# A two-block transformer on one core: ScalarE rounds the gained operand behind each product unit, and attention turns its probabilities a step later

### Which function is being tuned?

```python
D_MODEL, SEQ = 2048, 256
def first_block(x, mem, ...):          # mixer, attention over a memory, MLP
    h = h + hybrid_mixer(rms_norm(h, norm_mix), w_in, ...)          # ends in @ w_out
    h = h + memory_cross_attention(rms_norm(h, norm_cross), rms_norm(mem, mem_norm), wq, wk, wv, wo, ...)
    return h + sqrelu_mlp(rms_norm(h, norm_mlp), w_up, w_down)

def second_block(h, mem, ...):         # a pooling layer, then a sparse-attention layer
    h = pool_layer(h, mem, norm_g[0], a_w_in, a_w_pool, ...)
    shared = nsa_shared_kv(h, kv_norm_g, w_kv, cmp_pe, cmp_w1, cmp_w2, positions)
    h = nsa_layer(h, mem, positions, norm_g[1], b_w_in, ..., shared)
    return rmsnorm(h, final_g)

def rmsnorm(x, g):
    return x * lax.rsqrt(jnp.mean(x * x, axis=-1, keepdims=True) + 1e-6) * g
def memory_attention(q, mem, mem_g, w_mem_kv):     # 4 heads, 256 keys
    kv = (rmsnorm(mem, mem_g) @ w_mem_kv).reshape(b, m, 2, 4, 128)
    p = jax.nn.softmax(jnp.einsum('bshd,bmhd->bhsm', q, kv[:, :, 0]), axis=-1)
    return jnp.einsum('bhsm,bmhd->bshd', p, kv[:, :, 1])
# nsa_attention: 12 heads, each the gated sum of three such softmax branches under masks
```

### Which lines change?

ScalarE takes over the high parts of the gained operand: a copy of `hT` with the gain as scale, two tiles behind each unit of the residual product's last block, in the same loop in which it makes the weights' high parts and squares `hT`. VectorE waits for a new semaphore and makes the low parts only. The same is done for the operand of the last layer, beside `win_v`. In `cross_out`, whose product is short, four tiles are made at a time. At the other three ends the last residual group is now added before the squares are folded. In every attention the probabilities of item n-3 are turned and the values of item n-4 weighed at step n, so each attention has one step more, over which the same units are spread.

```diff
+        LAG = 3
             def attend_step(which, n):
                 if n < end:
                     scores(n)
-                if first <= n - 2 < end:
-                    turn_probs(n - 2)
-                if first <= n - 3 < end:
-                    weigh_values(n - 3)
+                if first <= n - LAG < end:
+                    turn_probs(n - LAG)
+                if first <= n - LAG - 1 < end:
+                    weigh_values(n - LAG - 1)
             def attend(which, units=(), trail=()):
-                for n, beside in enumerate(side_by_side(units, len(which) + 3)):
+                for n, beside in enumerate(side_by_side(units, len(which) + LAG + 1)):
...
+            def square(c, squares):
+                act.activation(squares[:, c * 1024:c * 1024 + 1024], flat_h(4 * c), ACT.Square).then_inc(norm_squares, 1)
+
+            def h_high_parts(slot, cols, t0, n):
+                for t in range(t0, t0 + n):
+                    last = act.activation(x_high[:, t, :], hT[:, t, :], ACT.Copy,
+                                          scale=gains[:, slot, cols.start + t:cols.start + t + 1])
+                last.then_inc(h_high, 1)
+
+            def norm_turn(name, slot, cols, squares=scratch, freed=0):
+                g = PLAN[name]
+                high_parts(name, but_last=True)
+                for u in range(8):
+                    high(1)
+                    if u == 0:
+                        act.wait_ge(evacuated, g.g0 + 3)
+                    if 0 <= u - freed < 6:
+                        h_high_parts(slot, cols, 2 * (u - freed), 2)
+                    if u in (1, 3, 5):
+                        square(u // 2, squares)
+                high(TURN_UNITS)
+                act.wait_ge(evacuated, g.g0 + 4)
+                square(3, squares)
+                h_high_parts(slot, cols, 12, 4)
...
-            high_parts("mix_out")
-            norm_squared("mix_out", pair_tile(16, 16))
+            norm_turn("mix_out", 0, G_CROSS, pair_tile(16, 16))
...
-            high_parts("cross_out")
-            norm_squared("cross_out")
+            g = PLAN["cross_out"].g0
+            high_parts("cross_out", but_last=True)
+            for u in range(8):
+                high(1)
+                if u in (3, 5, 7):
+                    c = u // 2 - 1
+                    act.wait_ge(evacuated, g + c + 1)
+                    if c < 2:
+                        h_high_parts(0, G_MLP, 4 * c, 4)
+                    square(c, scratch)
+            h_high_parts(0, G_MLP, 8, 4)
+            high(TURN_UNITS)
+            act.wait_ge(evacuated, g + 4)
+            square(3, scratch)
+            h_high_parts(0, G_MLP, 12, 4)
...
-            norm_squared("down3")
+            norm_turn("down3", 0, G_2A)
...
-            norm_squared("out0")
+            norm_turn("out0", 1, G_KV, freed=2)
...
-            for name in ("sel_v", "win_k", "win_v"):
+            for name in ("sel_v", "win_k"):
                 high_parts(name)
+            for u in range(8):
+                high(1)
+                h_high_parts(0, G_2B, 2 * u, 2)
...
-            def gained(slot, cols, t0, n):
-                tiles_ = range(t0, t0 + n)
-                for t in tiles_:
-                    last = dve.tensor_scalar(x_high[:, t, :], hT[:, t, :],
-                                             gains[:, slot, cols.start + t:cols.start + t + 1], None, ALU.mult)
-                then(last)
-                for t in tiles_:
+            def h_low_parts(slot, cols, t0, n):
+                highs[0] += 1
+                dve.wait_ge(h_high, highs[0])
+                for t in range(t0, t0 + n):
                     last = dve.scalar_tensor_tensor(out=x_low[:, t, :], in0=hT[:, t, :],
                                                     scalar=gains[:, slot, cols.start + t:cols.start + t + 1],
                                                     in1=x_high[:, t, :], op0=ALU.mult, op1=ALU.subtract)
...
-                dve.wait_ge(evacuated, g.g0 + 3)
-                for c in range(4):
-                    if c == 3:
-                        fold_three(squares)
-                        residual_group(name, 3)
-                        dve.wait_ge(evacuated, g.g0 + 4)
-                    for q in range(2):
-                        if free_after:
-                            dve.wait_ge(units_used, free_after(2 * c + q))
-                        last = gained(slot, cols, 4 * c + 2 * q, 2)
-                    last.then_inc(x_ready, 1)
+                for p in range(6):
+                    last = h_low_parts(slot, cols, 2 * p, 2)
+                    if p % 2:
+                        last.then_inc(x_ready, 1)
+                residual_group(name, 3)
+                fold_three(squares)
+                h_low_parts(slot, cols, 12, 4).then_inc(x_ready, 1)
                 fold_last(squares)
```

More of the change, by code:

```diff
@@ L164, in build_program @@
         x_ready = sem("x_ready")
+        h_high = sem("h_high")
         out_ready = sem("out_ready")
@@ L1178, in high, with high_parts @@
                 made[0] += count
-            def high_parts(name, root=None):
+            def high_parts(name, root=None, but_last=False):
                 g = PLAN[name]
@@ L1195, in high_parts @@
                     high(8 * max(turns, 0))
-                if turns >= 0:
+                if turns >= 0 and not but_last:
                     high(8)
@@ L1207, in flat_h @@
                 return hT[:, t:t + 4, :].rearrange("p a t -> p (a t)")
-            def norm_squared(name, squares=scratch):
-                for c in range(4):
-                    if c == 3:
[L1213 to L1216, removed]
+            def square(c, squares):
[20 more added lines that the diff above has]
+                h_high_parts(slot, cols, 12, 4)
             def root(columns=False):
@@ L1313, in attend @@
                 first, end = which[0], which[-1] + 1
-                for k, beside in enumerate(side_by_side(units, len(which) + 3)):
+                for k, beside in enumerate(side_by_side(units, len(which) + LAG + 1)):
                     n = first + k
@@ L1318, in attend @@
                         exps(n)
-                    if first <= n - 2 < end:
-                        keep_turned(n - 2)
+                    if first <= n - LAG < end:
+                        keep_turned(n - LAG)
                     if n == SILU_STEP:
@@ L1404, in _ @@
             high(TRAIL)
-            high_parts("cross_out")
-            norm_squared("cross_out")
+            g = PLAN["cross_out"].g0
[13 more added lines that the diff above has]
+            h_high_parts(0, G_MLP, 12, 4)
             for part in range(4):
                 high_parts(f"up{part}", None if part else root)
-                high_parts(f"down{part}")
-            norm_squared("down3")
+                if part < 3:
+                    high_parts(f"down{part}")
+            norm_turn("down3", 0, G_2A)
             high_parts("pool_qm", root)
@@ L1431, in _ @@
             high_parts("pool_mix")
-            high_parts("out0")
-            norm_squared("out0")
+            norm_turn("out0", 1, G_KV, freed=2)
             high_parts("cmp_kv", lambda: root(columns=True))
@@ L1603, in _ @@
             normed = [0]
-            def gained(slot, cols, t0, n):
-                tiles_ = range(t0, t0 + n)
-                for t in tiles_:
-                    last = dve.tensor_scalar(x_high[:, t, :], hT[:, t, :],
-                                             gains[:, slot, cols.start + t:cols.start + t + 1], None, ALU.mult)
-                then(last)
-                for t in tiles_:
+            highs = [0]
+            def h_low_parts(slot, cols, t0, n):
+                highs[0] += 1
+                dve.wait_ge(h_high, highs[0])
+                for t in range(t0, t0 + n):
                     last = dve.scalar_tensor_tensor(out=x_low[:, t, :], in0=hT[:, t, :],
@@ L1634, in fold, with residual_and_operand @@
                 fold_last(squares)
[L1636 to L1641, removed]
+            def residual_and_operand(name, slot, cols, squares=scratch):
                 g = PLAN[name]
@@ L1781, in attend @@
                         normalise(n - 1)
-                    if first <= n - 3 < end:
-                        keep_out(n - 3)
+                    if first <= n - LAG - 1 < end:
+                        keep_out(n - LAG - 1)
                 dve.wait_ge(out_kept, outs_before[end])
@@ L1982, in _ @@
                 split_tile_group(16 + 4 * c, c, 4)
-            residual_and_operand("mix_out", 0, G_CROSS, behind("mix_out"), pair_tile(16, 16))
+            residual_and_operand("mix_out", 0, G_CROSS, pair_tile(16, 16))
             scale_known()
@@ L1995, in _ @@
             dve.wait_ge(evacuated, g.g0)
[L1996 to L2005, removed]
+            residual_group("cross_out", 0)
+            residual_group("cross_out", 1)
+            h_low_parts(0, G_MLP, 0, 4).then_inc(x_ready, 1)
+            residual_group("cross_out", 2)
```

(11 more changed lines are left out.)

### Where does the old version spend its time?

How to read it: one execution, slowest core, us unless ns; L and a number is a source line. 1 busy time by engine, 2 the same in 40 slices (tenths; PEclk the granted TensorE clock), 3 DMA queues, 4 the chain that set the end, 5 groups by cost and what they waited for, 6 DMA issues and landing times. The chain is left out here.

```text
span 2487.4 us, 41786 instructions
## 1 busy us (share of the span) xinstructions
PE 2354.0 (95%) x16661; PEld 2197.0 (88%) x16661; DVE 991.0 (40%) x1418; ACT 1054.6 (42%) x1344; POOL 2077.9 (84%) x1940
## 2 busy tenths in 40 slices
PE   6999998988998899999999999999999998999997
PEld 6989997778997898898998999999899988988886
DVE  3025663555263652031121130723816553255553
ACT  4444445555345343333333333443333434344543
POOL 6888986766997699999999998788997997864586
PEclk9999999989999999999999999999999999999999
DMA  5554444343553446555555555455455456433343
GB/s 188 187 170 144 146 149 129 119 170 119 175 166 134 153 153 200 189 175 197 187 186 189 184 185 170 157 186 157 153 193 163 153 187 191 153 119 102 103 144 127
DMA packets 207145, 401.16 MB, mean 161 GB/s; under 512 B 10514, under 2 KB 21012, under 8 KB 206356
## 3 DMA queue, kind: packets, MB, share of 16 engines
q1 hardware_dynamic: 206996, 399.04, 49.6%
HBM read 396.92 MB, written 2.10 MB: 160 GB/s over the span
## 5 line engine op out<-in xcount | busy, mean ns | idle before, releaser
L605 POOL TENSOR_TENSOR w_low<-ring,w_high 128x512 fp32r<-128x512 f32 (+3 forms) x1872 | 2068.2, 1137 | 387.2 <-ACT w_high L1171 380.1
L1171 ACT ACTIVATE w_high<-ring 128x1024 fp32r<-128x1024 f32 (+2 forms) x760 | 787.8, 1039 | 1275.9 <-PE bank L638 1264.8
L638 PE MATMUL bank<-x_high,w_high 128*128 128x256 f32 x3972 | 1149.8, 289 | 38.2 <-POOL w_low L605 22.1
L638 PE MATMUL bank<-x_low,w_high 128*128 128x256 f32 x3972 | 1132.4, 285 | 0.0
L638 PE MATMUL bank<-x_high,w_low 128*128 128x256 f32 x3972 | 1131.9, 285 | 0.0
L638 PEld LDWEIGHTS bank<-x_high,w_high 128*128 128x128 f32 x3972 | 769.0, 194 | 57.1 <-issue 30.7
L638 PEld LDWEIGHTS bank<-x_low,w_high 128*128 128x128 f32 x3972 | 769.2, 194 | 2.3 <-issue 1.7
L638 PEld LDWEIGHTS bank<-x_high,w_low 128*128 128x128 f32 x3972 | 768.8, 194 | 0.1
L638 PE MATMUL bank<-w_high,hidden 128*128 128x512 f32 x768 | 236.4, 389 | 0.0
L638 PE MATMUL bank<-w_high,x_high 128*128 128x512 f32 x416 | 170.0, 409 | 8.2 <-POOL w_low L605 5.4
L638 PEld LDWEIGHTS bank<-w_high,hidden 128*128 128x128 f32 x768 | 144.0, 188 | 29.6
(11 more groups left out here) (288 smaller groups left out, 2006.6 us busy)
## 6 DMA issues: line engine op xcount, KB each, us to landing
ring<-in_w_in SPq DMA_DIRECT2D x64, 1024.0 KB, 5.4
ring<-in_w_up SPq DMA_DIRECT2D x64, 1024.0 KB, 5.3
ring<-in_w_down SPq DMA_DIRECT2D x64, 1024.0 KB, 5.1
ring<-in_w_out SPq DMA_DIRECT2D x48, 1024.0 KB, 5.1
ring<-in_a_w_in SPq DMA_DIRECT2D x32, 1024.0 KB, 5.2
ring<-in_b_w_in SPq DMA_DIRECT2D x32, 1024.0 KB, 5.3
ring<-in_w_kv SPq DMA_DIRECT2D x24, 1024.0 KB, 5.1
ring<-in_w_mem_kv SPq DMA_DIRECT2D x16, 1024.0 KB, 5.0
```

The costliest lines, as they stand in the source:

```text
L605: last = pool.tensor_tensor(w_low[:, u % UNITS, part], ring[:, u // 2, first:first + n], w_high[:, u % UNITS, part], ALU.subtract)
L638: mm = pe.matmul(out, lhs, rhs, start=start and n == 0, stop=stop and n == 2, skip_group_check=True)
L1171: act.activation(w_high[:, u % UNITS, 0:n], ring[:, u // 2, r0 * g.width:r0 * g.width + n], ACT.Copy)\
```

### How fast was the old version?

| What | Value |
|---|---|
| runs before | 2489.64, 2494.77, 2496.55 us |
| profiled execution | 2489.18 us, span 2487.4 us |
| granted TensorE clock, mean | 0.982 |
| PE busy | 2354.0 us (95%) x16661 |
| POOL busy | 2077.9 us (84%) |
| ACT busy | 1054.6 us (42%) |
| DVE busy | 991.0 us (40%) |

### What happened to the run time?

Change in run time: -1.2%.

The changed kernel takes 2465.70 us, the median of four runs (2460.85 to 2469.35), against 2495.66 us for the kernel before beside it (2489.64 to 2499.92). The ratio is 0.9881 with a 95% interval of 0.9852 to 0.9909: about 30 us faster. The profiled execution after took 2469.35 us. It is the slowest of its four, while the profiled one of before, at 2489.18 us, was faster than all four of its own, so the two spans differ by only 19.8 us.

A forecast was written before the change was run, and what follows sets the result against it. TensorE was taken to bound the kernel, idle for only 133.4 of 2487.4 us, so only ended idle stretches pay. 16 + 9 - 3 = 22 us off 2494.8 gave 2473 us, range 2462 to 2486.

The forecast's parts named there:

- the high parts count only where TensorE waits for what VectorE makes: Turns between products: VectorE's 80 high parts are mostly off TensorE's path, so removing them pays only at those turns.
- the forecast for the turns: 16 us taken back: 7 us at `cross_out`, 6 at the folded squares, 3 behind `win_v`.
- Behind `cross_out` the forecast took back 7 us: Waits of 4.6 and 2.4 us around `cross_out` end, 7 us gained.
- The step that the folded squares would be there in time: With only low parts left to VectorE, the folded squares are there before the sixth unit.
- For the folded squares behind `down3` and `out0` the forecast was 6 us: Of 6.7 us that TensorE waits for folded squares behind `down3` and `out0`, 6 us come back.
- the step that 3 of the 6.3 us behind `win_v` would come back: Last layer's operand: 3 of 6.3 us waiting for low parts return; the weights' low parts still limit there.
- The step that ScalarE's added work would not hold back the weights: ScalarE needs 3.0 us in three units of eight, against 2.88 us a unit; small beside buffers running four units ahead.
- The strongest case against: ScalarE delays weights' high parts, GpSimd can't catch up, five turns lose about 5 us each: about 2505 us; chance of slower 0.03.
- the step that one more step of distance removes 9 of 10.9 us of waits: Attention: TensorE waits 10.9 us for normalised probabilities; one more step of distance removes about 9 us.
- The new wait for the read-out of `nsa_qm`: Spreading puts the last unit of `nsa_qm` into the step that waits for its read-out, costing about 3 us.
- The net of attention: Attention: about 9 us gained from the longer distance, less about 3 us for the new `nsa_qm` wait.
- the sum of 22 us: Whole kernel: 16 us from the turns plus 9 in attention less 3 for the new wait, off 2494.8 us.

### Why was the prediction right, and where it was not?

- The main cause of the measured 30 us is that VectorE was late at the turns between products. The forecast said so: the high parts count only where TensorE waits for what VectorE makes. With the longer distance undone and ScalarE's high parts kept, the kernel took 2475.92 us against 2493.59 us, 17.7 us faster; the forecast for the turns was 16 us. With VectorE making the high parts again, in the new order and with the longer distance kept, it took 2479.55 us, 13.9 us above the changed kernel, with waits of 4.2 and 5.6 us back where 4.6 and 5.0 us had been. The second cause is attention's longer distance, 8.3 us when it was changed alone.
- Behind `cross_out` the forecast took back 7 us, and 7.1 us came, but partly by luck. The stretch became 9.3 us shorter, 33.3 to 24.0 us, with TensorE busy all the time: the 7.1 us of idle time were sized right, and 2.2 us more came from the same matmuls, which no longer ran at a granted clock of 0.95. Right behind it 2.2 us were lost again. The step that the folded squares would be there in time does not hold at this turn: TensorE waits 2.1 us for them, where it had not waited before, because it now comes earlier than VectorE's last fold. With the turns alone changed, this wait and the clock behind it cost 4.0 us.
- For the folded squares behind `down3` and `out0` the forecast was 6 us. Behind `down3` the wait fell from 1.7 to 0.3 us. At `out0` 31.7 us became 24.6 us, 5.0 us of it idle time and 2.1 us clock. VectorE folds the first three groups after its backlog of high and low parts; with the high parts gone, the last fold ended 18.7 us instead of 24.7 us after the start of that stretch, and the wait of 5.0 us is gone.
- Wrong was the step that 3 of the 6.3 us behind `win_v` would come back. The wait is 6.5 us after. There the last two operand tiles can be written only when the product's last unit has been multiplied, and the weights' low parts that TensorE then waits for need VectorE and GpSimd as before. VectorE was idle before its last two pairs in the changed kernel, 1.77 us each time, for ScalarE's high parts; less work for it frees nothing.
- The step that ScalarE's added work would not hold back the weights was right: at the turns behind `cross_out` and `out0` TensorE is busy for 24.00 of 24.00 us and 24.60 of 24.60 us. The copy takes 0.493 us instead of the 0.467 us of the copy out of the banks that it was sized by, which shows nowhere. The strongest case against, ScalarE and GpSimd falling behind, did not come; its time of about 2505 us was also added up wrongly, as five turns at 5 us each less attention's 6 us make 2494.8 + 25 - 6 = about 2514 us.
- In attention the step that one more step of distance removes 9 of 10.9 us of waits was wrong as such. The waits for normalised probabilities fell by 10.1 us, but 5.4 us more are waited for ScalarE's copy of turned probabilities (1.1 to 6.5 us), which comes next in the chain. The new wait for the read-out of `nsa_qm` is there and was oversized: 1.4 us, not 3 us.
- The net of attention, forecast as 9 - 3 = 6 us, measured 8.3 us with the distance changed alone. It is larger because of the clock, which the sum left out: in the last layer's attention 11.0 us were gained, of which only 4.9 us are idle time and 6.1 us come from the granted clock, 0.96 to 0.98, for the same matmuls. About 3 us were lost again in the first block's attention over the memory, 31.1 to 34.1 us, a loss that the forecast did not have.
- The total, 2473 us forecast and 2465.70 us measured, lies in the range. The stretches of the two traces add up to 7.1 + 1.4 + 7.1 + 11.0 - 3.0 = 23.6 us, and that the sum of 22 us comes so near to them is in part luck. Of these only 15.1 us are idle time, where the forecast had 22 us of it. The other 8.5 us are busy time that the same matmuls no longer took, and that the forecast did not have: mostly what the clock gave back, 2.2, 2.1 and 6.1 us in the two turns and the last attention, less 1.7 us in the earlier attention.
- No trace shows the 6 us between these 23.6 us and the 30 us of the medians. They go with the clock of whole executions: 25 runs of the kernel before had a mean granted clock of 0.977 to 0.986, the four of the changed one 0.984 to 0.989, and runs at the same 0.984 are 20 to 21 us apart (2489.11 us before, 2467.99 and 2469.35 us after). What raises the mean in the executions without a trace stays open.

### What carries over to other kernels?

Before moving work from one engine to another, find the few places where the bottleneck engine waits for the busy one: 80 instructions moved, and three turns of 20 to 33 us gave 13.8 of the 14.5 us by which the profiled executions with and without the move differ. Count a wait of the matmul engine at more than its length when the granted clock of its stretch is below 1: price the stretch from a like one with the clock at 1. When a wait is removed, look for the one that stood hidden behind it: the folded squares behind `cross_out` took back 2.1 us, ScalarE's copy in attention 5.4 us. When a pipeline's distance is made longer, look also for waits whose place is fixed by an item's number.

### What did the runs show of the hardware?

Beside a working GpSimd, VectorE's high and low parts took two and a half to four and a half times as long as without; ScalarE's high parts always took the same. In the changed kernel near `win_v`, VectorE's and GpSimd's timelines (start us, us, count behind the x):

```profile
2032.63 9.11 DVE L1642 SCALAR_TENSOR_TENSOR x_low<-hT,gains,x_high 128x256 fp32r<-128x256 f32 x8 [0.31 <-ACT x_high L1218]
2043.51 0.88 DVE L1642 SCALAR_TENSOR_TENSOR x_low<-hT,gains,x_high 128x256 fp32r<-128x256 f32 x2 [1.77 <-ACT x_high L1218]
```

```profile
2029.12 11.54 POOL L608 TENSOR_TENSOR w_low<-ring,w_high 128x512 fp32r<-128x512 f32 x8
2048.39 3.50 POOL L608 TENSOR_TENSOR w_low<-ring,w_high 128x512 fp32r<-128x512 f32 x2 [7.73 <-POOLq L601]
```

Up to 2040.7 us GpSimd works without a break, and VectorE's low parts take 9.11 / 8 = 1.14 us each; from there to 2048.4 us it stands still, and the same instruction takes 0.44 us. The high parts on VectorE behaved likewise in the kernel before, where GpSimd worked up to 2049.3 us and then stood still until 2058.1 us:

```profile
2044.01 2.69 DVE L1609 TENSOR_SCALAR x_high<-hT,gains 128x256 fp32r<-128x256 f32 x2
...
2050.92 0.61 DVE L1609 TENSOR_SCALAR x_high<-hT,gains 128x256 fp32r<-128x256 f32 x2
```

```profile
2039.74 9.54 POOL L605 TENSOR_TENSOR w_low<-ring,w_high 128x512 fp32r<-128x512 f32 x7
2058.13 3.50 POOL L605 TENSOR_TENSOR w_low<-ring,w_high 128x512 fp32r<-128x512 f32 x2 [8.85 <-ACT w_high L1171]
```

They took 1.35 us each beside GpSimd and 0.30 us without. So beside GpSimd a high part cost VectorE 1.35 us, and costs ScalarE 0.49 us. The Trainium skill, "SBUF — State Buffer", section "SBUF: two separate sides", says that VectorE and GpSimd share a pair of ports, that whoever starts first holds it for a whole instruction, VectorE where it runs in a mode that takes both pairs or reads two operands from SBUF, and that ScalarE never waits for it. The durations agree with that: 1.14 against 0.44 us and 1.35 against 0.30 us on VectorE, 0.49 us throughout on ScalarE; which engine held the ports no row shows.

ScalarE's copy with a gain column, from the changed kernel (min/median/max ns):

```profile
L1218 ACT ACTIVATE x_high<-hT,gains x80: 491/493/497, 707.9 to 2045.6; 128x256 fp32r<-128x256 f32 x80
```

It hardly varies, with GpSimd busy for 84% of the span. The Trainium skill, "ScalarE: Activation LUTs", section "What ACT_TABLE_LOAD costs", gives 186 ns plus 0.833 ns an element, and about 93 ns more for a pointer operand, from which an estimate for 256 elements is 492 ns; the 493 ns measured agree.

The granted clock fell in stretches where TensorE's waits were short but came again and again. In the last attention before the change, from 2190 us on, the longest wait was 1.6 us and there were six of them for probabilities; the mean clock was 0.95. In the changed kernel the longest wait there was 1.4 us, and the clock stayed at 1.00:

```profile
2190.00:2385.00 195.00, 184.31 (x1327) 171.82 (x1326) 102.83 (x328) 95.75 (x240) 107.38 (x143) 0.95 0.34 109
```

```profile
2190.00:2370.00 180.00, 172.99 (x1281) 159.01 (x1280) 99.92 (x318) 91.06 (x230) 106.79 (x139) 1.00 0.35 112
```

The Trainium skill, "TensorE: Matmul & The Clock Gate", section "A second HAM failure mode: psum-queue depth-cycling", tells of a kernel in which frequent small idle times between groups of matmuls let the clock swing between its two levels; the trace of the kernel before agrees, with its clock of 0.95, while in the changed kernel the waits, as many but shorter, left the clock at 1.00.
